# Half-split rounded attention gate dealt among transposes and scores in the hybrid stage of a two-block transformer kernel

**Trace summary.** One profiled execution on the slowest core, in us unless ns is written; L12 is line 12 of the kernel. 1 busy time (PEld: TensorE's weight loads), 2 busy tenths in 40 slices (PEclk: granted clock), 3 DMA queues, 4 the chain that ended last, 5 costly groups with the idle time before them and its releaser, 6 DMA issues.

```text
span 1513.9 us, 28557 instructions
## 1 busy us (share of the span) xinstructions
PE 1477.8 (98%) x10948; PEld 1055.0 (70%) x10948; DVE 752.7 (50%) x1252; ACT 575.4 (38%) x946; POOL 133.0 (9%) x116
## 2 busy tenths in 40 slices
PE   8999999999999999999999989999999999999997
PEld 8999978767598799999797856774444444444442
DVE  5555537464573765554799986772222212121223
ACT  5333353133352543333647596232222222222221
POOL 3200010100000000000278500000000000000000
PEclk9999999999999999999999999999999999999999
DMA  9955475310653395643956413569999987988995
GB/s 326 320 171 175 152 265 178 111 58 1 215 189 136 129 320 189 203 164 135 317 170 215 172 56 113 190 255 395 358 411 412 387 298 291 380 310 335 407 349 211
DMA packets 153774, 358.33 MB, mean 237 GB/s; under 512 B 12639, under 2 KB 59951, under 8 KB 147248
## 3 DMA queue, kind: packets, MB, share of 16 engines
q1 hardware_dynamic: 150704, 352.48, 63.9%
q0 software_dynamic: 1792, 3.09, 0.7%
q10 hardware_dynamic: 1152, 1.07, 0.2%
HBM read 581.99 MB, written 1.11 MB: 385 GB/s over the span
## 4 chain that ended last, share of the span: by engine, by line
PE 87%; DMA 4%; DVE 3%; ACT 3%; SPq 1%; issue 1%; ACTq 0%; DVEq 0%
PE bank L708 15%; PE bank L3303 12%; PE bank L667 8%; PE bank L3331 6%; PE bank L2367 6%; PE bank L1120 5%; PE bank L3232 4%; PE bank L3212 3%; PE bank L1941 3%; PE bank L1958 3%; PE bank L2352 2%; PE bank L1437 2%; PE bank L2379 2%; DMA ring<-in_w_exp_down 2%; PE bank L688 2%; DMA ring<-in_w_exp_gu 2%
## 5 line engine op out<-in xcount | busy, mean ns | idle before, releaser
L781 DVE TENSOR_TENSOR w_low<-ring,w_high 128x2048 fp32r<-128x2048 f32 x60 | 137.4, 2292 | 78.0 <-ACT w_high L746 78.0
L746 ACT ACTIVATE w_high<-ring 128x2048 fp32r<-128x2048 f32 x60 | 114.6, 1913 | 64.3 <-PE bank L667 59.2
L3331 PE MATMUL bank<-ring,arena 128*32 128x512 f32 x768 | 116.5, 593 | 0.4 <-ACT xT L3596 0.2
L3331 PE MATMUL bank<-arena 128*32 128x512 f32 x256 | 115.8, 593 | 0.0
L3303 PE MATMUL bank<-ring,xT 128*32 128x512 f32 x768 | 113.3, 592 | 2.3 <-DMA ring<-in_w_exp_gu 1.5
L3303 PE MATMUL bank<-ring,xn 128*32 128x512 f32 x768 | 112.9, 592 | 2.1 <-DVE xn L3527 1.3
L3533 DVE SCALAR_TENSOR_TENSOR arena<-bank,arena 128x256 f32<-128x256 f32 x32 | 15.5, 483 | 196.4 <-ACT arena L3605 196.4
L3303 PE MATMUL bank<-arena,xT 128*32 128x512 f32 x256 | 113.0, 592 | 0.0
L3303 PE MATMUL bank<-arena,xn 128*32 128x512 f32 x256 | 112.5, 592 | 0.0
L2611 DVE SCALAR_TENSOR_TENSOR bank<-arena,sm,bank 128x256 f32<-128x256 f32 x232 | 91.1, 480 | 0.0
L3605 ACT ACTIVATE arena<-bank 128x256 f32<-128x256 f32 x32 | 12.3, 384 | 206.7 <-PE bank L3303 206.7
(11 more groups left out here) (651 smaller groups left out, 3124.8 us busy)
## 6 DMA issues: line engine op xcount, KB each, us to landing
ring<-in_w_exp_gu SPq DMA_DIRECT2D x256, 512.0 KB
ring<-in_w_exp_gu SPq DMA_DIRECT2D x66, 1024.0 KB, 5.9
ring<-in_w_exp_down SPq DMA_DIRECT2D x128, 512.0 KB
arena<-in_w_exp_gu SPq DMA_DIRECT2D x128, 512.0 KB
ring<-in_w_exp_down SPq DMA_DIRECT2D x33, 1024.0 KB, 9.0
arena<-in_w_exp_down SPq DMA_DIRECT2D x64, 512.0 KB
ring<-in_w_in SPq DMA_DIRECT2D x42, 768.0 KB, 6.1
ring<-in_ffn_w_gate SPq DMA_DIRECT2D x21, 1024.0 KB, 7.0
```

Of the source, the lines that this page charges most:

```text
L746: ac.eng.activation(high[:], raw_piece(s, p), ACT.Copy).then_inc(high_set[p], 1)
L781: v.eng.tensor_tensor(low[:], raw_piece((base + a) % NS, p), high[:].bitcast(F32), ALU.subtract).then_inc(low_set[p], 1)
L3331: ins = mm(ps[6 + n][r, :], hidT[:, j, r], down_of(g, i)[:, j, n * 512:(n + 1) * 512], start=j == 0, stop=j == 1, skip_group_check=True)
```

**Timings so far.**

| | us |
|---|---|
| time, median of 3 runs (1515.55 to 1516.8) | 1516.43 |
| the profiled execution | 1515.62 |
| its span | 1513.9 |
| TensorE (PE) busy | 1477.8 (98%) |
| VectorE (DVE) busy | 752.7 (50%) |
| ScalarE (ACT) busy | 575.4 (38%) |
| GpSimd (POOL) busy | 133.0 (9%) |

**Task.**

```python
proj = h @ w_in
ca, cb, q, k, v, gate_conv, gate_attn = jnp.split(proj, offsets, axis=-1)
y_conv = conformer_conv(ca, cb, conv_dw, conv_dw_b, conv_ln_g, conv_ln_b, w_pw2, b_pw2)
#   glu, 31-tap depthwise convolution, silu(layer_norm(.)), @ w_pw2 + b_pw2
y_attn = diff_attention(q, k, v, cos, sin, ...)
#   8 heads of 2 maps: a = softmax(s1) - lam * softmax(s2), causal; rms_norm(a @ v)
merged = jax.nn.sigmoid(gate_conv) * y_conv + jax.nn.sigmoid(gate_attn) * y_attn
x = x + g1 * (merged @ w_out)
```

**Change tried.** The attention gate's blocks 12 and 13 become rounded products, cut in four halves (`cut_halves` 22 to 25). TensorE's list takes them half a block at a time, between the turning of the normalised convolution and of the queries and keys, and the two tiles' scores. The convolution's tokens are turned to rows a block earlier, and the layer norm comes ahead of the keys' rotation. VectorE writes the low parts of halves 21 to 25 and of the first two halves of w_pw2; GpSimd takes the rounded convolution features' low part and the last two halves of w_pw2. VectorE copies the keys out as well as the queries. Tile 1's maximum on VectorE comes ahead of the w_pw2 halves, its exponentials on ScalarE ahead of the last two of them, and the attention gate's sigmoids follow these. The convolution products run as tiles 0 and 1 of the first column half, then of the second. Some buffers move. Tile 1's squares for the head norm go from VectorE to ScalarE.

```diff
-            for half in cut_halves[BY_VEC:-1]:
+            def half_part(half):
                 eng.wait_ge(half_high, half.number)
                 eng.tensor_tensor(half.low, half.cut(wide[half.block % NS], half.k),
                                   half.high.bitcast(F32), ALU.subtract).then_inc(pool_low, 1)
+
+            for half in cut_halves[BY_VEC:BY_POOL]:
+                half_part(half)
+            eng.wait_ge(silu_high_set, 1)
+            eng.tensor_tensor(silu_low[:], acc, silu_high[:].bitcast(F32), ALU.subtract)\
+               .then_inc(silu_low_set, 1)
+            for half in conv_halves[2:4]:
+                half_part(half)
...
-            for k in range(22):
+            for k in range(26):
...
-            kT_home = ring_tail[(first + 3) % NS]
-            for k, (place, left) in enumerate(((places[1], cut_halves[19]),
-                                               (places[2], cut_halves[20]),
-                                               (places[0], cut_halves[21]),
-                                               (kT_home, scores_read))):
+            x_home = ring_tail[(first + 3) % NS]
+            for k, (place, left) in enumerate(((places[2], cut_halves[23]),
+                                               (places[0], cut_halves[24]),
+                                               (places[1], cut_halves[25]),
+                                               (x_home, x_read))):
                 conv_halves.append(Half(first + 14 + k // 2, by_rows, k % 2, place, left))
-            for k, (place, left) in enumerate(((out_places[0], weights_read),
-                                               (out_places[1], weights_read),
-                                               (places[1], conv_halves[0]),
-                                               (places[2], conv_halves[1]))):
+            for k, (place, left) in enumerate(((places[2], conv_halves[0]),
+                                               (places[0], conv_halves[1]),
+                                               (x_home, conv_halves[3]),
+                                               (out_place, weights_read))):
                 out_halves.append(Half(first + 16 + k // 2, by_rows, k % 2, place, left))
+
+            conv_low = cut_halves[BY_VEC - 1].number + len(cut_halves) - BY_POOL + 2
...
-                if half is cut_halves[-1]:
-                    wait(qk_ready, OF_LOW)
+                if k >= BY_POOL:
+                    wait(half_low, cut_halves[BY_VEC - 1].number + k + 1 - BY_POOL)
...
+            def gate_rows(block, m, banks):
+                half = cut_halves[2 * block - 2 + m]
+                high, low = half_parts(half)
+                for t, b in enumerate(banks):
+                    for c in range(4):
+                        for i, (w, x) in enumerate(PAIRS):
+                            ins = mm(ps[b][:], x_parts[x][:, 4 * m + c, t * P:(t + 1) * P],
+                                     (high, low)[w][:, c, :], start=m == c == i == 0,
+                                     stop=m == 1 and c == 3 and i == 2, skip_group_check=True)
+                    if m:
+                        ins.then_inc(act_full, 1)
+                if m:
+                    half.left_by = (act_full, to_act.n)
+                    pe.block += 1
+                    release.append((act_full, to_act.n))
+                else:
+                    ins.then_inc(gate_rows_read, 1)
+                    half.left_by = (gate_rows_read, block - 11)
 
             def conv_product(t, n):
                 both = conv_halves[2 * n:2 * n + 2]
                 high, low = [half.high for half in both], [half.low for half in both]
-                wait(half_low, cut_halves[BY_VEC - 1].number + 2 * n + 2)
+                if n:
+                    wait(pool_low, BY_POOL - BY_VEC + 2)
+                else:
+                    wait(half_low, conv_low)
...
             for block in range(4, 8):
                 split_projected(to_act, block, x_parts)
             conv_to_tokens(0)
-            for block in range(8, 12):
+            for block in range(8, 11):
                 split_projected(to_act, block, x_parts)
             conv_to_tokens(1)
+            split_projected(to_act, 11, x_parts)
+            wait(ln_ready, 1)
+            to_features(to_act, lambda t: convT[:, t])
             wait(qk_ready, OF_Q)
             to_features(to_vec, lambda t: qk[:, t].rearrange("p m d -> p (m d)"))
             wait(qk_ready, OF_K)
-            to_features(to_act, lambda t: qk[:, T + t].rearrange("p m d -> p (m d)"))
-            wait(qkT_set, 2)
+            to_features(to_vec, lambda t: qk[:, T + t].rearrange("p m d -> p (m d)"))
+            banks = [to_act.fill() for _ in range(T)]
+            gate_rows(12, 0, banks)
+            wait(qkT_set, 1)
             scores(0)
+            gate_rows(12, 1, banks)
+            scores(1, slice(0, 2))
+            banks = [to_act.fill() for _ in range(T)]
+            gate_rows(13, 0, banks)
+            scores(1, slice(2, 4))
+            scores_read.left_by = (vec_full, to_vec.n)
+            gate_rows(13, 1, banks)
+            x_read.left_by = (act_full, to_act.n)
+            wait(silu_low_set, 1)
+            conv_product(0, 0)
+            conv_product(1, 0)
+            release.append((vec_full, to_vec.n))
             wait(bias_loaded, 32)
             for n in range(2):
                 b = to_act.fill()
                 mm(ps[b][:], gate1_rows[:].to_broadcast([P, P]),
                    bias_rows[:, n * 512:(n + 1) * 512], start=True, stop=True)\
                     .then_inc(act_full, 1)
-            to_features(to_act, lambda t: convT[:, t], (ln_ready, 1), 8)
-            scores(1)
-            scores_read.left_by = (vec_full, to_vec.n)
-            projected(to_act)
-            projected(to_act)
             soft_to_keys(0, to_vec)
-            turned0.append((vec_full, to_vec.n))
-            wait(silu_low_set, 1)
-            conv_product(0, 0)
+            conv_product(0, 1)
             values(0)
-            conv_product(0, 1)
+            conv_product(1, 1)
+            release.append((vec_full, to_vec.n))
             soft_to_keys(1, to_act)
             weights_read.left_by = (act_full, to_act.n)
-            conv_product(1, 0)
-            release.append((vec_full, to_vec.n))
             values(1)
             y_features(0)
-            conv_product(1, 1)
-            release.append((vec_full, to_vec.n))
             pe.block += 4
...
-            last = cut_halves[-1]
-            wait(half_high, last.number)
-            tt(last.low, last.cut(wide[last.block % NS], last.k), last.high.bitcast(F32),
-               ALU.subtract).then_inc(qk_ready, 1)
-            x = qk[:, T:2 * T]
-            do(tt(x, x, along(ss[:, T:2 * T], HD), ALU.mult))
-            do(tt(x, x, every(kg, T, MAPS), ALU.mult))
-            turn(x)
-            do(ts(ss[:, 0:T], ss[:, 0:T], HD ** -0.5, None, ALU.mult))
-            for c in range(0, HEADS, 2):
-                b = mine.take()
-                do(cp(qT[:, c:c + 2, :], view(ps[b], 0, (2, S))), vec_free)
-            e.sem_inc(qkT_set, 1)
+            vec_half(v, cut_halves[21])
             wait(convT_set, 4)
             do(tt(mean, sums[:, :, 0], sums[:, :, 1], ALU.add))
             do(ts(mean, mean, -1.0 / D, None, ALU.mult))
             v.ask()
-
-            def layer_norm():
-                v.answer()
-                do(e.reciprocal(var, var))
-                for t in range(T):
-                    do(ts(convT[:, t], convT[:, t], mean[:, t:t + 1], var[:, t:t + 1], ALU.add,
-                          ALU.mult))
-                e.sem_inc(ln_ready, 1)
-
-            for t in range(T):
+            x = qk[:, T:2 * T]
+            do(tt(x, x, along(ss[:, T:2 * T], HD), ALU.mult))
+            do(tt(x, x, every(kg, T, MAPS), ALU.mult))
+            v.answer()
+            do(e.reciprocal(var, var))
+            for t in range(T):
+                do(ts(convT[:, t], convT[:, t], mean[:, t:t + 1], var[:, t:t + 1], ALU.add,
+                      ALU.mult))
+            e.sem_inc(ln_ready, 1)
+            turn(x)
+            vec_half(v, cut_halves[22])
+            do(ts(ss[:, 0:T], ss[:, 0:T], HD ** -0.5, None, ALU.mult))
+            for dst in (qT, kT):
+                for c in range(0, HEADS, 2):
+                    b = mine.take()
+                    do(cp(dst[:, c:c + 2, :], view(ps[b], 0, (2, S))), vec_free)
+            e.sem_inc(qkT_set, 1)
+            vec_half(v, cut_halves[23])
+
+            def score_maps(t, maps):
+                b = mine.take()
+                dst = tiles[t][:, maps[0]:maps[-1] + 1:2, :]
+                got = view(ps[b], 0, (len(maps), (t + 1) * P))
                 if t:
-                    layer_norm()
-                    vec_half(v, conv_halves[0])
-                for maps in bank_heads(t, MAPS):
-                    b = mine.take()
-                    dst = tiles[t][:, maps[0]:maps[-1] + 1:2, :]
```

(172 more changed lines are left out.)

**After the run.** New time over old: 1.0053, so slower.

The changed kernel takes 1524.99 us (median of 4 runs, 1523.21 to 1527.59), the kernel before 1516.62 us beside it: ratio 1.0053, 95% interval 1.0037 to 1.0068. It is 8.4 us slower. The profiled execution took 1524.82 us, its span is 1523.1 us.

What follows compares the result with a forecast made beforehand. TensorE bounds the stage, VectorE sets the pace: 5.5 us saved and an earlier first convolution product (7 us) are given back by later waits, so the stage ends 5 us later: 1521.4 us, predicted as 1521, range 1514 to 1527.

Steps and rivals of the forecast that it cites:

- The saving: Attention gate product on TensorE: 27.7 us plain, 22.2 us as 96 rounded passes, so 5.5 us go.
- VectorE ahead of the first convolution product: VectorE's in-order list from about 873 us, 39.7 us, starts that product near 915 instead of 922: 7 us gained.
- the wait for scores: VectorE's list ahead of the first convolution product: about 2 us allowed for scores.
- GpSimd's last two halves: Convolution halves rounded only near 926, 4.6 us each on GpSimd; second column product waits to 933, 3 us lost.
- The tail: VectorE's late sub-norm and output roundings cost TensorE 2.6 and 4.6 us; last three output products start at 969, against 964.
- The way to the other side: VectorE's waits overlap better, GpSimd is quick while VectorE idles: 1506 us; faster by over 0.2% given 0.14.
- The 15 us of idle time and saved product: In the stage: the gain available, of which two thirds would stay in the faster case, giving 1506 us.

**Why the prediction was right in direction and short in size.**

The main cause: TensorE waits for work that VectorE, ScalarE and GpSimd hand on in a fixed order. Between 860 us and 985 us it idles 15.2 us instead of 5.9, and these 9.3 us are more than the 5.0 us that the rounded gate saves. The long waits are 6.5 us ahead of the first convolution product, 2.5 ahead of the first output product and 2.9 ahead of the turning of tile 1's features. The forecast named all three, and put the change at 5 us slower; it is 8.4 us slower.

- **The saving.** The forecast took 5.5 us off the gate product. The trace has its four halves at 5.55, 5.72, 5.73 and 5.7 us, 22.7 us in place of 27.7: 5.0 us saved. Eight throwaway matmuls ahead of the turning of the normalised convolution (they only kept TensorE busy) fell away too, 1.8 us.
- **VectorE ahead of the first convolution product.** The forecast added up VectorE's list from the normalised tokens on (873 us), allowed about 2 us for scores, and put that product at 915 us with TensorE idle from 908. The tokens came at 872.8, and the product started at 916.8, with TensorE idle from 910.3. The mechanism was right; the term sized too small is the wait for scores. VectorE stood idle for them twice, 2.05 and 1.64 us, 3.7 us in all. In TensorE's list a half of the gate product, 5.6 to 5.7 us, stands right ahead of each of these scores, so part of the dealing's price is paid here. Gate halves behind the scores were not tried.
- **GpSimd's last two halves.** The forecast had them ready at 933 us and 3 us lost. They came at 935.07, yet the trace shows hardly a wait, because TensorE's first product had been slowed by the low clock and TensorE arrived just then. With throwaway matmuls fitted into TensorE's waits the first product took 6.5 us instead of 9.4, and TensorE stood 2.8 us waiting for GpSimd. With the exponentials ahead of these halves shortened by 3.6 us as well (half of tile 1's maps left out), the third product came 2.8 us sooner behind the first, and the end of the stage with it. So the chain of tile 1's maximum, its exponentials, ScalarE's high parts and GpSimd's low parts holds the front.
- **The tail.** The forecast had the first output product at 958 us (960.3), tile 1's features at 968 (970.5) and the last three products from 969 (972.5, 17.36 us long). The waits are those it named, 2.5 and 2.9 us against 2.6 and 4.6; the second is shorter since TensorE's first output product took 7.3 us at a lowered clock, 5.7 at the full one. With tile 1's norm put ahead of the last two roundings alone, the second wait fell to 0.2 us, 1.2 us came up at the next product, and the ratio to the kernel before fell from 1.0053 to 1.0034 (the intervals overlap; the end of the stage came 2.1 us earlier). No other reordering tried gave anything back.
- **The missing term.** The forecast had no clock. The granted clock falls to 0.50 after the 6.5 us wait and to 0.66 after those in the tail, and by the spans of the same products at the full clock TensorE loses 2.9 us at the front and 3.0 us in the tail. The bill of the stage: 9.3 us more idle, 5.9 us of low clock, 5.0 and 1.8 us less work, 8.4 us; measured 8.5 (989.69 against 981.16). Most of the 5.9 us is hidden. With the clock held at 1.00 by throwaway matmuls in all three waits the front's gain became a wait for GpSimd, and of the tail's 3.0 us 1.6 came back: from the third convolution product to the end of the stage it took 53.0 us instead of 54.6. The ratio stayed at 1.0052, so on the whole kernel even that gain is not shown; in the execution that was traced, 1.3 us of it went on a low clock earlier in the stage.
- **Why 5 us and not 8.4.** Each hand-over came about 2 us later than in the forecast's sum: 1.8 us at the first convolution product, 2.1 at GpSimd's halves, 2.3 at the first output product, 2.5 at tile 1's features. The delay is there from the first one on, where the wait for scores was 1.7 us too short. The low clock adds the rest: turning tile 1's features took 1.97 us instead of 1, the three output products 17.36 instead of 17.0.
- **The way to the other side** did not come: GpSimd took its 4.6 us per half also beside an idle VectorE, and the idle time grew instead of being filled. The 15 us of idle time and saved product that it started from are too many: TensorE idled 7.6 us between 770 and 1000 us in the kernel before, and with 5.5 us of product that is 13.1.

Open: whether another order makes the rounded gate pay. The shorter chain at the front (2.8 us, in a kernel that leaves out half of tile 1's maps) and tile 1's norm put first in the tail (2.1 us) make up more than half of the stage's 8.5 us, but no run joins them in a kernel that does the whole work. Putting the convolution halves first failed by a collision (1.0075), and an order without it was not tried. Some 0.7 us of the longer span lie behind stage E and were not followed.

**What to carry to other kernels.**

When a product is made cheaper by work of other engines, add up those engines' lists up to each hand-over, and not the busy shares: VectorE was 50% busy over the span and still set the pace in the one stage that mattered. A lowered clock behind a wait is a sign of the wait; before filling it, look at what the quicker engine would meet next. And a list's order can be right for a reason that the list doesn't show, here that two engines rounding at the same time held each other up, 11.44 us instead of 4.49 for VectorE's two roundings.

**What the runs showed of the hardware.**

VectorE and GpSimd subtracting two tensors that both lie in SBUF take turns. Alone a half takes VectorE 2.29 us and GpSimd 4.61. With the convolution halves put first on both engines, groups by tile give for the same instructions (ns: least/median/most, then first and last start in us):

```profile
L621 DVE TENSOR_TENSOR ring_low<-ring,ring_tail x5: 2291/2292/6584, 883.7 to 913.0; 128x2048 fp32r<-128x2048 f32 x5
L2283 POOL TENSOR_TENSOR ring_low<-ring,ring_tail x2: 5421/6007/6593, 912.0 to 917.3; 128x2048 fp32r<-128x2048 f32 x2
```

VectorE's second half starts at 913.0 and GpSimd's first ends at 917.4 (911.97 and 5.42 us): 6.58 us is this GpSimd turn of 4.4 us and VectorE's own 2.2. GpSimd's low part of the convolution features beside VectorE's maximum (one input) cost neither anything: 4.61 and 4.42 us. The Trainium skill, "SBUF — State Buffer", section "Who interferes with whom", says that a VectorE instruction with two SBUF inputs contends with a GpSimd instruction that reads SBUF, and that a reduction doesn't. The trace agrees in both, with 6.58 us against 2.29 for the subtraction and 4.42 us for the maximum, as in the kernel before, where GpSimd stood idle.

The clock after a short wait is not the same from run to run: behind the 1.8 us wait for the query copies near 878 us the granted clock stayed at 1.00 in the changed kernel, and it fell to 0.83 between 880 and 890 us in the run with fitted throwaway matmuls, all of which stand behind this place.
